# The order of all engines between the first loads and the attention heads of a hybrid decoder layer

## The chip, the cores and the metric

One Trainium2 chip, eight cores, one program on all of them. Each core computes 64 of the 512 rows of the output and reads all weights for itself. There is no exchange between cores. The metric is the time in microseconds of the slowest core.

## The reference

```python
hn = _modulate(_rmsnorm(h, norm_mix[l]), sh1, sc1)      # sh1.. = silu(c) @ w_ada + b_ada, six vectors
proj = hn @ w_in[l]                                     # u | q | k | v | qi | ki | wi
y_ssm = _s5_mixer(u, ...)                               # diagonal state space scan over 512 steps, gelu, gate
qr, kr = _rope(_rmsnorm(q, q_norm)), _rope(_rmsnorm(k, k_norm))
qir, kir = _rope(qi), _rope(ki)
y_attn = _dsa_mixer(qr, kr, v, qir, kir, wi)            # relu(qir.kir)*wi, top 128 keys, softmax
h = h + g1 * (concat(_rmsnorm(y_ssm), _rmsnorm(y_attn)) @ w_out[l])
hn2 = _modulate(_rmsnorm(h, norm_ffn[l]), sh2, sc2)
up = _causal_dwconv(hn2 @ w_up[l], conv_w, conv_b)      # width 3
h = h + g2 * ((gelu(gate) * val) @ w_down[l])
```

SEQ 512, D_MODEL 1024, 8 heads of 64, 32 groups of 16 channels and 64 states in the state space part, D_FF 2816. Everything is f32.

## The kernel before

It is written out by hand, one instruction list for each engine, with semaphores. The order in which an engine's code is written is the order in which it works; `wait_ge` blocks everything behind it on that engine.

**Stages.** (1) The core loads its 512 rows, normalizes them, transposes them and makes `hn_t`; in the same loop TensorE computes the columns of sh1 and sc1 (`first_mod`) and the product `u`. (2) VectorE meanwhile computes the rotary angles and the powers of the state space part, then the output weights `lag_w` (`output_weights`). (3) TensorE computes `qi`, `wi`, `ki` and the lag products (L1278), which go through `lags` and the DRAM tensor `lag_dram` to become the matrix `s5_m`. (4) From there to the heads: the four blocks of `k` (`window_product`, L1300), each read by ScalarE (`read_k`, with the squares for its norm) and rotated by GpSimd (`rotate`, L293 to L300); the chunk states (L1325), which VectorE scans in two halves (`scan`, L989 to L1008); eight index scores (L1336), a relu on ScalarE and a weighted sum on VectorE (`add_score`, L1018); 16 rounds of `top_k` (L1023, L1024); `y` of the state space part, q, v, the glu. (5) A loop over eight heads: TensorE makes logits (L1417), VectorE adds the mask and finds the maximum (L1061), ScalarE takes exp (L702), TensorE transposes. (6) Output projection, second norm, MLP (L1544, L1554 up, L1605 down).

**Late pieces.** Four of the six modulation vectors (shift 2, scale 2, gate 1, gate 2) are made by VectorE, in 16 pieces of 1 MB of `w_ada`. Piece i is loaded by SP into half i % 2 of `ada_ring`, once piece i-2 was used, and `late_ada(i)` on VectorE multiplies and adds it into `acc` (L895, L897: two instructions a piece). Pieces 0 to 3 make shift 2, 4 to 7 scale 2, 8 to 11 gate 1, 12 to 15 gate 2. The sums of shift 2 and scale 2 over partitions are eight transposes each on TensorE (into `MOD2_BANK`) and eight activations with an accumulator on ScalarE (L681).

**Loads.** SP issues nearly all of them (L313), in program order, and a wait for a slot, for piece i-2 or for an operand of a store holds all later loads back. ScalarE's queue issues a few small ones (positions, the state space inputs `s5_b` and `s5_c`, masks). Weights of 2 MB go through `RING`, which says which slot each takes.

```python
LATE_ADA_AT = {1: 10, 2: 11, 4: 12, 5: 13}     # in the loop over heads: after logits(h), which piece
```

Of the kernel before, what the change touches and what calls it, by code (L numbers as in the profile page):

```python
# [1709 lines left out]
```

## Time and profile before

| | us |
|---|---|
| median of three runs | 323.68 (323.34 to 333.99) |
| the profiled execution | 323.42 |
| its span, on the slowest core | 321.6 |
| spans of the other seven | 317.5 to 321.5 |

The span runs from the first to the last instruction of the slowest core; 1.8 us of the profiled execution lie around it. A row of a timeline gives start, busy time, engine, line and what it writes from what, and in brackets how long the engine stood idle before it and what ended the wait. PEld is TensorE's weight load, POOL is GpSimd, ACT ScalarE, DVE VectorE, SPq the queue of loads.

### The profile page before, as it was taken

The page shows a single profiled execution, that of the slowest core. Times are in us where ns is not written, and L with a number is a line of the kernel's source. Part 1 is how long each engine was busy: PE and PEld are TensorE (multiplying, and loading weights), DVE is VectorE, ACT ScalarE, POOL GpSimd, SP SyncE. Part 2 cuts the span into 40 slices and gives each one's busy share as a digit, 9 for nine tenths or more (in the row PEclk, how much of TensorE's full clock was granted, in tenths as well). Part 3 has the DMA queues.
Part 4 walks back from the last instruction along what each step waited for, and adds up shares of the span by engine and source line. Part 5 has one row for each costly group of instructions (what it writes and reads, how often), then busy time and mean ns, then how long its engine had stood idle before and what let it go on. Part 6 is the DMA issues. An engine that isn't in the chain of part 4 may idle for free.

```text
span 321.6 us, 6128 instructions; the slowest of 8 cores (317.5 to 321.6 us)
## 1 busy us (share of the span) xinstructions
PE 285.8 (89%) x2412; PEld 163.2 (51%) x2412; DVE 217.1 (67%) x512; ACT 113.7 (35%) x353; POOL 60.8 (19%) x90
## 2 busy tenths in 40 slices
PE   5479999999099949997999998899999999999990
PEld 5444444476064613453645343565565665666660
DVE  4668999999993899899999566856511514517210
ACT  3472444534830204521553442521250522526000
POOL 5009990000100136590912000000000000000000
PEclk9958999999758988995999999999999999999997
DMA  6989999959959598275599997699999999999001
GB/s 169 327 278 360 341 333 333 318 170 312 323 186 278 171 244 221 104 193 216 171 339 320 353 318 295 206 330 316 339 333 320 363 335 341 357 341 356 3 2 33
DMA packets 14018, 85.63 MB, mean 266 GB/s; under 512 B 2915, under 2 KB 3715, under 8 KB 6245
## 3 DMA queue, kind: packets, MB, share of 16 engines
q1 hardware_dynamic: 13205, 84.18, 79.7%
q10 hardware_dynamic: 784, 1.05, 1.1%
q8 instruction: 19, 0.31, 0.4%
q14 instruction: 10, 0.08, 0.1%
HBM read 83.28 MB, written 1.95 MB: 265 GB/s over the span
## 4 chain that ended last, share of the span: by engine, by line
PE 47%; DVE 28%; DMA 16%; SPq 3%; issue 3%; ACT 1%; DVEq 0%
PE bank L1544 12%; DMA ada_ring<-in_w_ada 9%; PE bank L1300 8%; PE bank L1554 6%; PE bank L1605 6%; DVE acc L897 4%; DMA stat<-in_pos_cols 4%; DMA r_x<-in_x_win 3%; SPq L313 3%; PE bank L1163 2%; PE bank L1242 2%; PE bank L1336 2%; PE bank L1363 2%; PE bank L1533 1%; PE bank L1460 1%
## 5 line engine op out<-in xcount | busy, mean ns | idle before, releaser
L1300 PE MATMUL bank<-ring,hn_t 128*128 128x512 f32 x128 | 61.1, 625 | 0.0
L1300 PEld LDWEIGHTS bank<-ring,hn_t 128*128 128x128 f32 x128 | 24.4, 199 | 34.3 <-issue 34.1
L897 DVE SCALAR_TENSOR_TENSOR acc<-ada_ring,silu_c,acc 128x1024 f32<-128x1024 f32 x28 | 38.5, 1375 | 2.9 <-DMA ada_ring<-in_w_ada 2.1
L1142 DVE SCALAR_TENSOR_TENSOR r_t<-bank,vec_cols,r_t 128x64 f32<-128x64 f32 x44 | 12.2, 277 | 39.2 <-ACT r_t L763 39.2
L1215 PE MATMUL bank<-ring,hn_t 128*128 128x512 f32 x64 | 31.6, 623 | 1.7 <-DMA ring<-in_w_in 1.7
L754 ACT ACTIVATE r_c<-bank 128x256 f32<-128x256 f32 x22 | 7.2, 378 | 35.0 <-PE bank L1533 22.5
L1544 PE MATMUL bank<-ring,r_p 128*64 128x256 f32 x160 | 18.5, 382 | 0.0
L1215 PEld LDWEIGHTS bank<-ring,hn_t 128*128 128x128 f32 x64 | 11.5, 199 | 12.0 <-issue 8.7
L1163 PEld LDWEIGHTS bank<-ident,r_x 128*128 128x128 f32 (+2 forms) x96 | 10.6, 174 | 10.9 <-issue 5.2
L1163 PE MATMUL bank<-ident,r_x 128*128 128x128 f32 (+2 forms) x96 | 13.2, 288 | 2.5 <-ACT r_x L702 2.0
L293 POOL TENSOR_TENSOR r_v<-r_v,r_rope 128x512 f32<-128x512 f32 x4 | 7.4, 1860 | 36.4 <-ACT r_v L647 36.3
L763 ACT ACTIVATE r_t<-bank,vec_cols 128x64 f32<-128x64 f32 x44 | 14.2, 407 | 0.0
L1544 PEld LDWEIGHTS bank<-ring,r_p 128*64 128x64 f32 x160 | 11.1, 137 | 5.5 <-issue 0.5
L1144 DVE SCALAR_TENSOR_TENSOR r_t<-bank,vec_cols,r_t 128x64 f32<-128x64 f32 x44 | 12.5, 284 | 1.6
L1182 PE MATMUL bank<-ring,tmp 128*32 128x256 f32 x128 | 9.5, 418 | 4.3 <-DMA ring<-in_w_ada 4.3
L1023 DVE MAX8 stat<-r_cc 66x8 f32<-66x512 f32 x16 | 11.1, 691 | 0.5
L1199 PE MATMUL bank<-ident 128*128 128x128 f32 x60 | 8.4, 310 | 3.3 <-POOL ident L438 3.3
L702 ACT ACTIVATE r_x<-r_x,stat 66x512 f32<-66x512 f32 x8 | 5.7, 717 | 14.3 <-DVE stat L1061 14.3
L1024 DVE MATCH_REPLACE8 r_cc<-stat,r_cc 66x512 f32<-66x512 f32 x16 | 10.8, 672 | 0.0
L1199 PEld LDWEIGHTS bank<-ident 128*128 128x128 f32 x60 | 8.2, 225 | 3.3 <-POOL ident L438 3.3
L1242 PE MATMUL bank<-ring,hn_t 128*64 128x256 f32 x64 | 9.8, 473 | 0.0
L1554 PE MATMUL bank<-ring,r_p 128*32 128x256 f32 x160 | 9.7, 382 | 0.0
(349 smaller groups left out, 556.8 us busy)
## 6 DMA issues: line engine op xcount, KB each, us to landing
ada_ring<-in_w_ada SPq DMA_DIRECT2D x16, 1024.0 KB, 9.5
ring<-in_w_up SPq DMA_DIRECT2D x10, 1024.0 KB, 17.5
ring<-in_w_in SPq DMA_DIRECT2D x9, 1024.0 KB, 13.2
ring<-in_w_ada SPq DMA_DIRECT2D x8, 1024.0 KB, 15.7
r_v<-in_w_up SPq DMA_DIRECT2D x2, 2048.0 KB, 19.2
r_x<-in_x_win SPq DMA_DIRECT2D x4, 512.0 KB, 8.3
r_x<-lag_dram SPq DMA_DIRECT2D x1, 2048.0 KB, 14.8
ring<-in_w_out SPq DMA_DIRECT2D x2, 1024.0 KB, 10.9
```

Source lines behind the costliest of these rows:

```text
L763: A.activation(conv[:, n % 2, b, :], bank[6 + n % 2][:, b * NQ + HALO:(b + 1) * NQ], ACT.Identity, scale=vec_cols[:, C_W2 + f:C_W2 + f + 1 ...
L897: ins = V.scalar_tensor_tensor(dst, rows[:, k, :], by, dst, ALU.mult, ALU.add)
L1142: link(V.scalar_tensor_tensor(dst, src[:, 1:OWN + 1], vec_cols[:, C_W1 + f:C_W1 + f + 1], dst, ALU.mult, ALU.add))
L1144: signal(V.scalar_tensor_tensor(dst, src[:, 0:OWN], vec_cols[:, C_W0 + f:C_W0 + f + 1], dst, ALU.mult, ALU.add), "conv_ready")
L1163: return T.matmul(dst, src, ident[at:at + n, at:at + n], is_transpose=True, start=True, stop=True)
L1199: T.matmul(bank[3][:, 0:P], ident[:], ident[:], start=True, stop=True)
L1215: ins = T.matmul(bank[t][:], hn_t[:, k, t * P:(t + 1) * P], w[:, k, :], start=(k == 0), stop=(k == KD - 1))
L1242: T.matmul(dst[OWN * nb:OWN * nb + OWN, 0:256], hn_t[:, k, SEQ - OWN:], wk[:, k, 256 * nb:256 * nb + 256], start=(k == 0), stop=(k == KD - 1))
L1300: ins = T.matmul(dst[:], hn_t[:, k, t * P:(t + 1) * P], wk[:, k, :], start=(k == 0), stop=(k == KD - 1))
L1544: ins = T.matmul(bank[n % 2][OWN * v:OWN * v + OWN, 0:256], hn2_t[:, k, HALO:], wk[:, k, 256 * v:256 * v + 256], start=(k == 0), stop=(k = ...
L1554: ins = T.matmul(bank[2 + n % 2][at:at + 32, 0:256], hn2_t[:, k, 0:32], wk[:, k, 256 * v:256 * v + 256], start=(k < 2), stop=(k >= KD - 2))
L1605: ins = T.matmul(bank[4 + piece][OWN * nb:OWN * nb + OWN, 0:256], ff_t[:, f, :], wk[:, i, at:at + 256], start=(f == 0), stop=(f == FT - 1))
```

## The change

**First loads.** The first two row blocks (of 128 rows) of the weights of `u` come one by one between the halves of `ada0` and `ada1`, in place of both behind `ada0`; the second has a semaphore of its own, `u_second`. The loads of `s5_b` and `s5_c` go from ScalarE's queue to SP's, behind `u`'s first half and behind its second; `d_eye` is loaded later, with the masks.

**Lag products to heads.** VectorE: directly behind `output_weights(1)` it copies `ki_cols`, rotates the index queries and keys and adds the skip term to the lags; the turns of the scan (L949 to L954) and late pieces 1 to 3 follow. The two scans are parted by four of the eight scores. Before the mask is ready (L1052) eight pieces were used (0 to 7) and not ten; the loop over heads takes pieces 8 to 13 behind heads 0, 1, 2, 4, 5, 6. TensorE: block 0 of k comes before the transposes of the index queries, block 1 before the first score; scores and k blocks use other banks. ScalarE reads the lags between the two halves of the grouping of u. SP: pieces 3 to 6 go behind the load of `s5_m`, with v and out0 among them; piece 9 and up1 go ahead of piece 10.

**Shift and scale 2.** Their transposes and sums leave the stretch before v and stand in the loop over heads, at its start and behind heads 2 (TensorE), and behind heads 1 and 4 (ScalarE).

**GpSimd.** Its list of instructions is the same before and after; it rotates each block of k when ScalarE has read it, and ScalarE now reads blocks 1 and 2 earlier in its list.

```diff
-LATE_ADA_AT = {1: 10, 2: 11, 4: 12, 5: 13}
+LATE_ADA_AT = {0: 8, 1: 9, 2: 10, 4: 11, 5: 12, 6: 13}
-MOD2_BANK = (3, 7, 4, 5)
+MOD2_BANK = (0, 1, 0, 1)
+K_IN_BANK = (0, 3, 0, 3)
+SCORE_BANK = (1, 2, 4, 5, 4, 5, 1, 2)
...
             half_load("ada0", w_ada[0][:, 0:4, :], 0)
+            load(w_u[:, 0:1, :], w_in[0][:, 0:1, :], "u_begun")
             half_load("ada0", w_ada[0][:, 4:8, :], 1)
-
-            load(unit("u", KD)[:, 0:2, :], w_in[0][:, 0:2, :], "u_begun")
-            load(unit("u", KD)[:, 2:4, :], w_in[0][:, 2:4, :], f"slot_loaded{SLOT_OF['u']}0")
-            ring_load("ada1", w_ada[1])
+            half_load("ada1", w_ada[1][:, 0:4, :], 0)
+            load(w_u[:, 1:2, :], w_in[0][:, 1:2, :], "u_second")
+            half_load("ada1", w_ada[1][:, 4:8, :], 1)
+            load(w_u[:, 2:4, :], w_in[0][:, 2:4, :], f"slot_loaded{SLOT_OF['u']}0")
+            load(s5_b, s5_inputs, "s5_b_loaded")
+            ring_load("ada2", w_ada[2])
             half_load("u", w_in[0][:, 4:8, :], 1)
-            ring_load("ada2", w_ada[2])
+            load(s5_c, s5_outputs, "s5_c_loaded")
...
             dve.wait_ge(S["x_zero"], 1)
-            scan(0)
-            scan(1)
-            late_ada(5)
...
-            for h in range(HEADS):
+            scan(0)
+            late_ada(2)
+            for h in range(4):
                 add_score(h)
-            late_ada(6)
-            late_ada(7)
-            top_k(2)
-            late_ada(8)
-            top_k(2)
+            scan(1)
+            for h in range(4, HEADS):
+                add_score(h)
+            late_ada(3)
+            late_ada(4)
+            top_k(4)
+            late_ada(5)
```

VectorE behind `output_weights(1)`: before, the last turn of the scan (L954), then the unit matrix for the skip term, and only then the copy of the index keys (L962).

```order
L953 TENSOR_TENSOR r_c<-r_p 128x1024
L954 TENSOR_TENSOR r_t<-r_t,r_c 128x1024 [waits dve_chain]
L958 TENSOR_REDUCE stat<-ident 128x16 [waits ident_ready,mask_d_loaded,turn_ready]
L959 TENSOR_TENSOR d_eye<-d_eye,stat 128x64 [waits dve_chain]
L962 COPY r_b<-bank 128x256 [waits ki_mm,dve_chain]
L964 TENSOR_SCALAR stat<-bank 66x8 [waits wi_mm,ki_cols_read]
```

After, at the same copy (now L957):

```order
L288 TENSOR_TENSOR r_l<-r_l,r_c 128x8x128 [waits dve_chain]
L957 COPY r_b<-bank 128x256 [waits ki_mm,lag_w_ready]
L959 TENSOR_SCALAR stat<-bank 66x8 [waits wi_mm,ki_cols_read]
L295 TENSOR_TENSOR r_d<-r_d,r_rope 128x256 [waits qi_read,wi_ready]
L299 TENSOR_TENSOR tmp<-r_d,r_rope 128x4x32 x2
L302 TENSOR_TENSOR r_d<-r_d,tmp 128x256 [waits dve_chain]
```

The copy now stands behind the last instruction of the output weights (L288, formerly L286); the six turns and two instructions of a late piece no longer stand between them.

SP's list from the load of q to that of out0, before:

```order
L313 DMA ring<-in_w_in 128x2048 [waits slot_used2]
L313 DMA ring<-in_w_in 128x2048
L313 DMA ada_ring<-in_w_ada 128x2048 [waits ada_used]
L313 DMA ring<-in_w_in 128x2048 [waits slot_used0]
L313 DMA ring<-in_w_in 128x2048
L313 DMA ada_ring<-in_w_ada 128x2048 [waits ada_used]
L313 DMA lag_dram<-up 16x8x64 [waits lag_d_added,zeros_stored]
L313 DMA lag_dram<-up 16x8x64 x7
L313 DMA bb_diag<-in_x_query 128x768 [waits lags_stored]
L313 DMA r_x<-lag_dram 128x1x4096 [waits u_t]
L313 DMA ada_ring<-in_w_ada 128x2048 [waits ada_used] x3
L313 DMA ring<-in_w_out 128x2048 [waits slot_used1]
```

After:

```order
L315 DMA ring<-in_w_in 128x2048 [waits slot_used2]
L315 DMA ring<-in_w_in 128x2048
L315 DMA lag_dram<-up 16x8x64 [waits lag_d_added,zeros_stored]
L315 DMA lag_dram<-up 16x8x64 x7
L315 DMA bb_diag<-in_x_query 128x768 [waits lags_stored]
L315 DMA r_x<-lag_dram 128x1x4096 [waits u_t]
L315 DMA ada_ring<-in_w_ada 128x2048 [waits ada_used] x2
L315 DMA ring<-in_w_in 128x2048 [waits slot_used0]
L315 DMA ring<-in_w_in 128x2048
L315 DMA ring<-in_w_out 128x2048 [waits slot_used1]
L315 DMA ring<-in_w_out 128x2048
L315 DMA ada_ring<-in_w_ada 128x2048 [waits ada_used] x2
```

The stores of the lags and the load of `s5_m` (r_x<-lag_dram) moved ahead of v (slot 0) and of two late pieces.

SP's list from out1 to the loads of the MLP, before:

```order
L313 DMA ada_ring<-in_w_ada 128x2048 [waits ada_used]
L313 DMA r_l<-in_w_out 128x4096 [waits y_mm]
L313 DMA ring<-in_w_up 128x2048 [waits slot_used2]
L313 DMA ring<-in_w_up 128x2048
L313 DMA s_x<-in_b_ada 64x512 x4
L313 DMA bb_diag<-in_b_ada 32x256 x4
L313 DMA ada_ring<-in_w_ada 128x2048 [waits ada_used] x2
L313 DMA r_v<-in_w_up 128x4096 [waits k_turned]
L313 DMA ada_ring<-in_w_ada 128x2048 [waits ada_used] x4
L313 DMA ring<-in_w_up 128x2048 [waits slot_used0]
```

After:

```order
L315 DMA ada_ring<-in_w_ada 128x2048 [waits ada_used] x2
L315 DMA r_l<-in_w_out 128x4096 [waits y_mm]
L315 DMA ring<-in_w_up 128x2048 [waits slot_used2]
L315 DMA ring<-in_w_up 128x2048
L315 DMA s_x<-in_b_ada 64x512 x4
L315 DMA bb_diag<-in_b_ada 32x256 x4
L315 DMA ada_ring<-in_w_ada 128x2048 [waits ada_used]
L315 DMA r_v<-in_w_up 128x4096 [waits k_turned]
L315 DMA ada_ring<-in_w_ada 128x2048 [waits ada_used] x6
L315 DMA ring<-in_w_up 128x2048 [waits slot_used0]
```

Pieces 7 and 8 (before: 9) stand ahead of out1 and up0, piece 9 (before: 10 and 11) between them and up1 (r_v<-in_w_up), and six pieces (before: four) behind up1.

## Rows read from the trace of the kernel before

**Rows 1.** The chain that ended last, in order of time: start, length, what.

```profile
163.83 18.91 DMA ada_ring<-in_w_ada
...
188.73 10.10 DMA ada_ring<-in_w_ada
```

**Rows 2.** Timeline of VectorE from the mask to head 7.

```profile
176.61 0.69 DVE L1052 SCALAR_TENSOR_TENSOR r_cc<-masks,r_cc 66x512 f32<-66x512 f32 x1
179.99 0.69 DVE L1061 CUSTOM_DVE_ANT_0 r_x<-bank,r_cc 66x512 f32<-66x512 f32 x1 [2.69 <-PE bank L1417]
...
182.85 2.61 DVE L897 SCALAR_TENSOR_TENSOR acc<-ada_ring,silu_c,acc 128x1024 f32<-128x1024 f32 x2 [0.95 <-DMA ada_ring<-in_w_ada]
...
194.91 0.75 DVE L895 TENSOR_SCALAR acc<-ada_ring,silu_c 128x1024 f32<-128x1024 f32 x1 [4.73 <-DMA ada_ring<-in_w_ada]
...
198.85 2.61 DVE L897 SCALAR_TENSOR_TENSOR acc<-ada_ring,silu_c,acc 128x1024 f32<-128x1024 f32 x2 [1.14 <-DMA ada_ring<-in_w_ada]
...
202.11 0.68 DVE L1061 CUSTOM_DVE_ANT_0 r_x<-bank,r_cc 66x512 f32<-66x512 f32 x1
```

**Rows 3.** Timeline of VectorE from 24 to 89 us.

```profile
24.27 0.17 DVE L902 CAST stat<-stat 128x6 f32<-128x6 int32 x1 [1.83 <-DMA stat<-in_pos_cols]
...
73.59 1.23 DVE L286 TENSOR_TENSOR r_l<-r_l,r_c 128x1024 f32<-128x1024 f32 x1
...
83.54 1.22 DVE L954 TENSOR_TENSOR r_t<-r_t,r_c 128x1024 f32<-128x1024 f32 x1
...
86.05 0.42 DVE L962 COPY r_b<-bank 128x256 f32<-128x256 f32 x1
...
88.62 0.29 DVE L300 TENSOR_TENSOR r_d<-r_d,tmp 128x128 f32<-128x128 f32 x1
```

**Rows 4.** Timeline of VectorE from the keys to the scores.

```profile
98.43 0.75 DVE L895 TENSOR_SCALAR acc<-ada_ring,silu_c 128x1024 f32<-128x1024 f32 x1 [0.92 <-DMA ada_ring<-in_w_ada]
...
105.63 0.69 DVE L989 TENSOR_TENSOR r_u<-bank,r_t 128x512 f32<-128x512 f32 x1 [5.13 <-PE bank L1325]
...
111.85 1.12 DVE L1003 TENSOR_TENSOR s_x<-r_u,r_t 128x72 f32<-128x72 f32 x1
...
122.09 0.23 DVE L1003 TENSOR_TENSOR s_x<-r_u,r_t 128x72 f32<-128x72 f32 x1
...
130.85 3.09 DVE L1018 SCALAR_TENSOR_TENSOR r_cc<-bank,stat,r_cc 66x512 f32<-66x512 f32 x4 [1.03 <-ACT bank L652]
```

**Rows 5.** Timeline of TensorE: the first u product, ki, and the wait behind the lag products.

```profile
23.56 3.57 PE L1215 MATMUL bank<-ring,hn_t 128*128 128x512 f32 x4 [1.70 <-DMA ring<-in_w_in]
...
72.33 3.67 PE L1265 MATMUL bank<-hn_t,tail_w 128*64 128x256 f32 x32
...
86.53 0.69 PE L1163 MATMUL bank<-ident,r_b 128*128 128x128 f32 x2 [6.74 <-DVE r_b L962]
```

**Rows 6.** Stretches: length, busy of the engines, TensorE's clock, DMA share, GB/s.

```profile
149.00:196.00 47.00, 47.00 (x230) 22.54 (x227) 36.55 (x85) 18.85 (x72) 10.49 (x15) 0.96 0.86 286
205.00:297.00 92.00, 90.92 (x1031) 57.67 (x1031) 41.08 (x147) 30.82 (x100) 0.00 (x0) 1.00 0.98 336
```

**Rows 7.** Timeline of ScalarE: grouping of u, half of the state weights, the lags.

```profile
76.60 7.73 ACT L610 ACTIVATE r_x<-r_x 64x2048 f32<-64x2048 f32 x2 [4.70 <-DMA r_x<-u_dram]
84.36 2.07 ACT L565 ACTIVATE r_v<-bank 128x512 f32<-128x512 f32 x4
86.29 0.63 ACT L615 ACTIVATE up<-bank 128x512 f32<-128x512 f32 x1
```

**Rows 8.** Timeline of GpSimd: the first instruction on block 0 of k.

```profile
111.02 1.86 POOL L293 TENSOR_TENSOR r_v<-r_v,r_rope 128x512 f32<-128x512 f32 x1 [24.90 <-ACT r_v L647]
```

**Rows 9.** The page's costliest groups: the two instructions of a top-k round; busy, mean ns | idle.

```profile
L1023 DVE MAX8 stat<-r_cc 66x8 f32<-66x512 f32 x16 | 11.1, 691 | 0.5
...
L1024 DVE MATCH_REPLACE8 r_cc<-stat,r_cc 66x512 f32<-66x512 f32 x16 | 10.8, 672 | 0.0
```

**Rows 10.** The page's DMA issues: median us from issue to landing last.

```profile
ada_ring<-in_w_ada SPq DMA_DIRECT2D x16, 1024.0 KB, 9.5
```

More of the change, by code:

```diff
@@ L598, in _ @@
                     load(masks[:], masks_in, "mask_d_loaded")
+                    load(d_eye[:], s5_skip, "mask_d_loaded")
             for t in range(TT):
@@ L607, in _, with group_u @@
             act.wait_ge(S["u_loaded"], 16)
-            for i in range(2):
+            def group_u(i):
                 gs = slice(GP * i, GP * (i + 1))
@@ L674, in read_values, with sum_mod2 @@
                 A.activation(v_tok[:, t, :], bank[V_BANK[t]][:], ACT.Copy).then_inc(S["v_tok_read"], 1)
-            for v in range(2):
+            def sum_mod2(v):
                 act.wait_ge(S["mod2_turned"], v + 1)
@@ L941, in _ @@
             link(output_weights(V, link, 1, vt_part), "lag_w_ready")
-            late_ada(1)
+            dve.wait_ge(S["ki_mm"], 1)
+            link(V.tensor_copy(ki_cols, bank[2][:, 0:SEQ // 2]), "ki_cols_read")
+            dve.wait_ge(S["wi_mm"], 1)
+            link(V.tensor_scalar(wi, bank[1][0:NQ, 0:HEADS], WI_SCALE, None, ALU.mult), "wi_ready")
+            dve.wait_ge(S["qi_read"], 1)
+            link(rotate_queries(V, link, tmp, 0), "qi_rot")
+            dve.wait_ge(S["mask_d_loaded"], 32)
+            dve.wait_ge(S["ident_ready"], 1)
+            link(V.tensor_reduce(eye, ident[:].rearrange("p (a h) -> p h a", h=CH), AX, ALU.add))
+            link(V.tensor_tensor(d_eye[:], d_eye[:], eye.unsqueeze(1).broadcast_to([P, 4, CH]), ALU.mult))
+            dve.wait_ge(S["lags_read"], 1)
+            signal(V.tensor_tensor(lags[:, 0], lags[:, 0], d_eye[:], ALU.add), "lag_d_added")
+            dve.wait_ge(S["ki_tok_t"], 1)
+            for t in range(TT):
+                at = SEQ // 2 + P * (t % 2) + HD * (t // 2)
+                link(rotate(V, link, bank[2][:, at:at + HD], ki_rot[:, t, 0, :], tmp, 0, t, 1))
+            link(V.tensor_copy(ki_rot[:, :, 1, :], ki_rot[:, :, 0, :]), "ki_rot_ready")
             dve.wait_ge(S["sin_ready"], 4)
@@ L1301, in window_product @@
                 return ins
+            pe.wait_ge(S["qi_read"], 1)
+            window_product(bank[0], "k", 0).then_inc(S["k_mm"], 1)
+            pe.wait_ge(S["qi_rot"], 1)
+            pe.wait_ge(S["wi_ready"], 1)
+            for c in range(3):
+                ins = flip(bank[1][:, P * c:P * c + P], rot_q[:, P * c:P * c + P])
+            ins.then_inc(S["qi_turned"], 1)
+            pe.wait_ge(S["ki_rot_ready"], 1)
+            for t in range(TT):
+                ins = flip(bank[2][:, t * P:(t + 1) * P], ki_rot[:, t].rearrange("p a d -> p (a d)"))
+            ins.then_inc(S["ki_turned"], 1)
             pe.wait_ge(S["u_grouped"], 2)
@@ L1407, in _, with turn_mod2 @@
             ins.then_inc(S["glu_mm"], 1)
+            def turn_mod2(v):
+                for k in range(KD):
+                    ins = flip(bank[MOD2_BANK[2 * v + k // 4]][:, k % 4 * P:(k % 4 + 1) * P], acc[:, v, k * P:(k + 1) * P])
+                ins.then_inc(S["mod2_turned"], 1)
+            pe.wait_ge(S["ada_used"], 4)
+            pe.wait_ge(S["v_tok_read"], 2)
+            turn_mod2(0)
             def logits(h):
```

146 lines of the change are left out of this document (62 added, 84 removed).

## The prediction

> **What bounds the kernel now.** I read the chain that ended last first. In its middle stand two loads of late pieces, 18.91 and 10.10 us [rows 1]. VectorE waited for them inside the loop over heads, and head 7's instruction (L1061) ends at 202.79 [rows 2]; the output projection and the MLP follow as one block. Then I read VectorE's timeline backwards from there, since the chain goes through VectorE's list most of the way. From the output weights (end 74.82 [rows 3]) to the mask (L1052, end 177.30 [rows 2]) VectorE works nearly without a break. Its waits are three: 0.92 for a late piece, 5.13 for the chunk states and 1.03 for a relu, 7.1 us together [rows 4]. The states are late because of VectorE itself: at 84.76 it still computes the turns of the scan [rows 3] while TensorE, done with the lag products, stands idle 6.74 us for a copy of ki of 0.42 us that is queued behind them [rows 3, 5]. From the mask to head 7 there are 25.5 us with four more waits, 2.69 for TensorE's first logits and 0.95, 4.73 and 1.14 for pieces [rows 2], 9.5 us. So what counts is VectorE's list from 74.8 to 202.8, and behind the mask the loads it waits for. From 205 to 297 TensorE is busy 90.92 of 92 us, with the DMA engines at a share of 0.98 and 336 GB/s [rows 6].
>
> **The change part by part, on VectorE's list.**
>
> First loads. TensorE's first product of u waited 1.70 us for its rows, which lay behind all of ada0 [rows 5]. Now the first block lies ahead of ada0's second half, so this wait goes; what follows it on TensorE is without a break up to ki, so ki (end 76.0 [rows 5]) and u come 1.7 us earlier. The positions wait on ScalarE's queue no longer behind `s5_b`; VectorE waited 1.83 us for them [rows 3]. It can win 0 to 1.8 by that. I take 0.6, since what VectorE multiplies next comes from GpSimd, which gains less. It turns out below that this term is taken back.
>
> ki and the lags first. The copy of ki now comes right behind the output weights, at 74.2 in place of 86.05, with ki done at 74.3. It and the rotation of the index queries take 2.9 (86.05 to 88.91), the two instructions of the skip term 1.3 (84.76 to 86.05) [rows 3]: VectorE stands at 78.5 and waits for the lags. ScalarE began grouping u at 76.60, now 1.7 earlier at 74.9; half of 7.73 us, the state weights of 2.07 and the lags of 0.63 [rows 7] end at 81.6. That is a **new wait of 3.1 us**, with the turns and piece 1 queued behind it. It swallows VectorE's earlier start: ScalarE decides here. Rotated keys, turns and piece 1 follow, and the first scan can begin near 95 instead of 105.63.
>
> Is TensorE there in time? Before, it needed from 86.53 to at most 105.6 for the work up to the first states [rows 4, 5], 19.1 us, block 0 of k at a lower clock and a wait for the index queries included. The same work now begins at 78.1, behind the lag products (79.8 less 1.7): by the 19.1 the states come at 97.2, without the wait and with a warm clock some us sooner, and VectorE needs them at 95. I take **all three waits as gone, minus 7.1** (at worst 2.2 of it comes back); the relu's too, because the scores lie further ahead of VectorE.
>
> Pieces moved. Ten pieces stood before the mask, now eight. A piece costs 2.61 us [rows 2], so **minus 5.2**, paid again behind the mask. The three short instructions of shift 2 move as well and I count them at nothing.
>
> Contention with GpSimd. While GpSimd rotated block 0 of k from 111.02 [rows 8], the short L1003 on VectorE took 1.12 us; the same instruction in the second scan took 0.23 [rows 4]. In the new order block 0 is read when the states are done, again on top of the first scan, and block 2 is read about when the fourth score is added, on top of the second scan, which had been free of it. Two or three more instructions stretched by 0.9: I take **plus 2.0**, and as bounds 0 and 5.6, three whole instructions of 1.86 [rows 8].
> [...]
>
> The mask is then ready at 177.3 - 0.6 - 7.1 - 5.2 + 3.1 + 2.0 = **169.5**. The wait of 2.69 us for TensorE at head 0 goes too. Both scans took from 105.63 to about 123 [rows 4]; with piece 2 and four scores (3.09 [rows 4]) between them they are done near 119, 4 us earlier than before, ahead of all that TensorE does from y to the logits, and the 16 transposes that stood ahead of v are gone. The mask comes 7.8 us earlier, so this is the closest race: if TensorE gains only those 4 us and a little, up to 2.5 us of wait come back.
>
> Behind the mask, VectorE and the loads take turns. Piece 8 is issued when piece 6 was used. From there to the mask lie nine rounds of 1.36 us busy (691 and 672 ns [rows 9]), some 1.5 with gaps, a piece, a norm and the two mask instructions, near 20 us: issue at 149.6. Behind it in the queue lie out1, up0 and the gate rows, with it 5.9 MB, at 336 GB/s 17.6 us. Piece 9 (issued 160.7) lands at 170.3, up1 (2.1 MB, 6.2 us) at 176.5, piece 10 (issued 172.8) at 179.6. On VectorE: head 0 ends at 170.2, piece 8 172.8, head 1 and the gate 174.1, piece 9 176.7, head 2 177.4; **wait 2.2**; piece 10 182.2, heads 3 and 4 183.6, piece 11 (landed 182.7) 186.2, head 5 186.9. Pieces 12 and 13 are issued at 182.2 and 186.2 into an empty queue. They need between 3.1 us (the bytes) and 9.5 (the median [rows 10]); I take 5, nearer to the first since nothing lies ahead of them: **waits of 0.3 and 0.7**. Piece 12 189.8, head 6 190.5, piece 13 193.8, head 7 **194.5**.
>
> The sums of shift and scale 2 in the loop are 16 transposes on TensorE and 16 short activations on ScalarE; both wait for VectorE at these heads, and piece 12 hides them. Without that cover they would cost a few us.
>
> The rest of the span hangs on head 7: its loads (up2 onward) are issued when piece 13 and the probabilities are done, both earlier by as much. The MLP keeps its length, as TensorE stays busy in it [rows 6]. End: 321.6 - (202.8 - 194.5) = 313.3 of span, with the 1.8 us around it **315.1**. The profiled execution took 323.42, 0.26 below the median of 323.68, so the median moves by the same 8.3 us, 2.6%.
>
> **Rivals.**
>
> *The late pieces land late.* For it speaks that the median of such a load is 9.5 us [rows 10], that up1 now stands ahead of six pieces in place of four, and that six pieces stand in the loop, each holding back the heads behind it. If pieces 10 to 13 all take 9.5 us from issue, they are used at 184.9, 188.9, 197.0 and 201.0, and head 7 ends at 201.7: 322.3 us. Against it: the 9.5 contains 149 to 196 with the DMA engines at 0.86 [rows 6], and part of that load is now earlier.
>
> *Slower, by one load.* If piece 10 takes 18.91 us and pieces 12 and 13 10.10 [rows 1], piece 10 lands at 191.7, piece 12 at 204.4, piece 13 at 208.4, and head 7 ends at 211.7: 332.3 us. With 10.10 for the last two it is slower than before from the point where piece 10 lands later than 182.8, 10 us behind its issue. The 18.91 lay behind out1, up0 and the gate rows, issued just ahead of it; those are now issued 20 us ahead of piece 10, and only up1 and what is left of them lie before it.
>
> *GpSimd holds VectorE* for the full 5.6 us: 318.7 us. For it: every block of k now falls on two-input work. Against it: only 0.9 was seen for an instruction.
> [...]
>
> *Better than that.* No contention (minus 2.0) and no waits for pieces (minus 3.2): 309.9 us. It needs DMA queues that are empty when piece 10 is issued.
>
> *The change doesn't do what it says.* GpSimd's list is the same in both kernels, so the rotation "once read" is only a matter of when ScalarE reads. If ScalarE's lags or block 0 of k decide, VectorE's waits come back under other names: about 321.
>
> **How the numbers follow.** Forecast 0.60, of which 0.03 lies above 317; better 0.18; GpSimd 0.08; late pieces 0.09; slower 0.03; not as said 0.02. The likeliest is the first, 315.1. The range takes in the bounds of contention and of the pieces: 308.5 to 321.5 leaves out the slow one, most of the late pieces and a little of the best. Two per cent, about what a measurement of this kernel can tell from no change, is 6.5 us: faster than 317.2 in 0.57 + 0.18 = 0.75, slower than 330.2 in 0.03, between in 0.22.
>
> **What the profile after would show.** TensorE idle behind the lag products under 2 us in place of 6.74. VectorE waiting near 79 for ScalarE's lags, about 3 us, then no wait over 1 us up to the mask. L1003's counterpart stretched in both scans. The mask ready at 169 to 170. A wait of about 2 us for piece 10, none over 1 for the others; head 7 done at 194 to 195. The prediction is wrong if VectorE waits again for states or relus, if pieces 10 to 13 cost over 6 us of waiting, or if TensorE waits for weights in the MLP.

## The result, and where the gain went

The changed kernel took **325.66 us** (median of 20 runs), the kernel before 324.75 beside it (20 runs): ratio **1.0058, 95% interval 1.0035 to 1.0081**. The forecast was 315.1, faster, with a range of 308.5 to 321.5. The time lies outside the range, and on the other side of no change: a small loss, clear of noise. The profiled execution took 325.61 us. "Step factors" below is VectorE's first product with them (L266 now); each milestone is the median of all eight cores of one profiled execution. In some runs a few cores had a lower granted clock (0.87 to 0.88 on cores 2 to 5 in the profiled run of e7_pieces_back) and took longer: the ratios leave such runs out (so they are not quotients of the medians given), e7_pieces_back and e8_after_again had too few others for a ratio, and the milestones of the former are medians of cores 0, 1, 6 and 7.

| milestone, us | before | changed |
|---|---|---|
| step factors begin | 38.9 | 40.6 |
| copy of ki | 85.5 | 76.1 |
| lags added to | 93.7 | 84.3 |
| first scan begins | 104.6 | 98.2 |
| last score added | 132.9 | 125.7 |
| mask ready | 176.0 | 173.9 |
| head 7's instruction ends | 200.1 | 202.1 |
| from there to the core's end | 119.2 | 118.8 |

So 7.2 us had been won up to the scores. At the mask 2.1 of them were left, and at head 7 none, minus 2.0. What follows head 7 kept its length, so the place is between 126 and 202 us. Before that, the first row shows a loss of 1.7 us right at the start.

The chain of waits on the slowest core (4) names what stands there. Columns: start, length, what.

```profile
4.63 17.17 DMA ring<-in_w_ada
...
64.11 5.34 DMA u_dram<-r_x
69.47 7.90 DMA r_x<-u_dram
77.38 3.96 ACT r_x L614
...
128.05 12.95 DMA ada_ring<-in_w_ada
...
177.29 11.56 DMA ada_ring<-in_w_ada
```

There are four loads: ada0's second half, u's way through DRAM and back, a late piece ahead of the mask (piece 5), and one behind it (piece 10). In [rows 1], the middle of the chain before, two late pieces stood. I go through the four in order, on core 4, the slowest. L908 and L910 are the two instructions of a late piece (formerly L895 and L897).

**Start.** TensorE, then VectorE:

```profile
21.94 1.94 PE L1190 MATMUL bank<-ring,tmp 128*32 128x256 f32 x16 [2.08 <-DMA ring<-in_w_ada]
23.80 2.57 PE L1225 MATMUL bank<-ring,hn_t 128*128 128x512 f32 x4
```
```profile
23.88 0.17 DVE L915 CAST stat<-stat 128x6 f32<-128x6 int32 x1 [1.78 <-DMA stat<-in_pos_cols]
...
40.50 1.27 DVE L266 TENSOR_TENSOR r_u<-r_bb,power 128x1024 f32<-128x1024 f32 x1 [3.23 <-POOL r_bb L492]
...
75.85 0.42 DVE L957 COPY r_b<-bank 128x256 f32<-128x256 f32 x1
...
84.03 0.22 DVE L969 TENSOR_TENSOR up<-up,d_eye 128x64 f32<-128x64 f32 x1 [4.64 <-ACT up L621]
...
94.65 3.26 DVE L910 SCALAR_TENSOR_TENSOR acc<-ada_ring,silu_c,acc 128x1024 f32<-128x1024 f32 x2
97.94 0.69 DVE L998 TENSOR_TENSOR r_u<-bank,r_t 128x512 f32<-128x512 f32 x1
```

The wait of u's product [rows 5] has become a wait of 2.08 us for ada0. u's product itself begins at 23.80 instead of 23.56, and the wait for the positions [rows 3] is still 1.78. VectorE now waits 3.23 us for GpSimd and starts later; in the kernel before it had no such wait. The copy of ki comes where the forecast had it, less that delay. The wait at the lags is 4.64 us and ends at 84.03, where I had 3.1 and 81.6.

**The lags.** ScalarE:

```profile
70.65 0.49 ACT L609 ACTIVATE r_d<-bank 128x384 f32<-128x384 f32 x1 [4.63 <-PE bank L1256]
77.38 3.96 ACT L614 ACTIVATE r_x<-r_x 64x2048 f32<-64x2048 f32 x1 [6.24 <-DMA r_x<-u_dram]
81.37 2.06 ACT L567 ACTIVATE r_v<-bank 128x512 f32<-128x512 f32 x4
83.30 0.63 ACT L621 ACTIVATE up<-bank 128x512 f32<-128x512 f32 x1
```

ScalarE begins grouping u (L614) at 77.38, 2.5 us later than I had assumed, and the lags (L621), which TensorE had ready at 79, are queued behind it.

**The loads of late pieces.** VectorE, and below it SyncE's queue. There a row of several loads starts with the issue of the first, and a long length holds waits between them:

```profile
141.10 1.28 DVE L910 SCALAR_TENSOR_TENSOR acc<-ada_ring,silu_c,acc 128x1024 f32<-128x1024 f32 x1 [3.68 <-DMA ada_ring<-in_w_ada]
...
173.85 0.69 DVE L1056 SCALAR_TENSOR_TENSOR r_cc<-masks,r_cc 66x512 f32<-66x512 f32 x1
174.58 0.69 DVE L1065 CUSTOM_DVE_ANT_0 r_x<-bank,r_cc 66x512 f32<-66x512 f32 x1
...
179.11 2.60 DVE L910 SCALAR_TENSOR_TENSOR acc<-ada_ring,silu_c,acc 128x1024 f32<-128x1024 f32 x2 [0.52 <-DMA ada_ring<-in_w_ada]
...
188.87 2.60 DVE L910 SCALAR_TENSOR_TENSOR acc<-ada_ring,silu_c,acc 128x1024 f32<-128x1024 f32 x2 [6.42 <-DMA ada_ring<-in_w_ada]
...
197.89 0.75 DVE L908 TENSOR_SCALAR acc<-ada_ring,silu_c 128x1024 f32<-128x1024 f32 x1 [1.35 <-DMA ada_ring<-in_w_ada]
...
204.37 0.69 DVE L1065 CUSTOM_DVE_ANT_0 r_x<-bank,r_cc 66x512 f32<-66x512 f32 x1
```
```profile
97.94 14.21 SPq L315 DMA_DIRECT2D ada_ring<-in_w_ada  x2
112.20 0.91 SPq L315 DMA_DIRECT2D ring<-in_w_in  x2
126.73 0.80 SPq L315 DMA_DIRECT2D ring<-in_w_out  x2
128.05 3.69 SPq L315 DMA_DIRECT2D ada_ring<-in_w_ada  x2
...
144.39 9.70 SPq L315 DMA_DIRECT2D ada_ring<-in_w_ada  x2
154.14 0.43 SPq L315 DMA_DIRECT2D r_l<-in_w_out  x1
...
165.85 0.35 SPq L315 DMA_DIRECT2D ada_ring<-in_w_ada  x1
166.24 0.56 SPq L315 DMA_DIRECT2D r_v<-in_w_up  x1
177.29 27.41 SPq L315 DMA_DIRECT2D ada_ring<-in_w_ada  x6
```

Piece 5 was issued at 128.05, when piece 3 had been used, and landed 12.95 us later. Right ahead of it in the queue lies out0 (2.1 MB), which was held until 126.73 and landed at 137.8; v had landed at 122.9. Piece 10 was issued at 177.29 and used at 188.87, 11.6 us later; up1 (2.1 MB) had been issued at 166.24 and landed at 185.7, 19.5 us later. TensorE's gaps have a price of their own: behind each of them its products take 3.6 us once, at a granted clock of 0.54, in place of 1.98 at 1.00 (1 is 2.4 GHz, 0.5 is 1.2). Between the mask and head 7 the granted clock was 0.82 in the median of the cores, 0.98 before. Yet VectorE hardly waited for TensorE there: not at all in the median, 1.25 us on core 4.

```profile
178.71 3.62 PE L1304 MATMUL bank<-ring,hn_t 128*128 128x512 f32 x4
...
183.50 1.98 PE L1304 MATMUL bank<-ring,hn_t 128*128 128x512 f32 x4
...
193.11 0.70 PE L1171 MATMUL bank<-ident,r_x 66*128 66x66 f32 x4 [3.63 <-ACT r_x L711]
...
195.64 3.68 PE L1304 MATMUL bank<-ring,hn_t 128*128 128x512 f32 x4
```

What I had promised to look for: TensorE's 6.74 us [rows 5] are gone (1.37 us for the weights of k are left), the waits for states and relu [rows 4] are gone, and so is head 0's [rows 2]. But the mask is ready at 174.5 and not at 169 to 170, and one of the marks for a wrong forecast is there: the pieces 10 to 13 cost over 6 us of waiting (6.42 + 1.35 + 0.33 = 8.1; with 0.52 for piece 9 it is 8.6).

### The profile page after: what moved, and what is told of

Read it like the earlier page. It is cut to its first block, busy times and chain, and to the rows that moved or that the text cites. A ratio compares the mean times of both kernels' runs of the same rounds, so it can differ in the third digit from the quotient of the medians.

```text
span 323.8 us, 6129 instructions; the slowest of 8 cores (314.7 to 323.8 us)
## 1 busy us (share of the span) xinstructions
PE 286.2 (88%) x2412; PEld 162.4 (50%) x2412; DVE 215.6 (67%) x512; ACT 114.4 (35%) x353; POOL 62.0 (19%) x90
## 4 chain that ended last, share of the span: by engine, by line
PE 48%; DVE 27%; DMA 17%; ACT 3%; issue 2%; SPq 1%; DVEq 0%
PE bank L1562 12%; PE bank L1225 9%; DMA ada_ring<-in_w_ada 8%; DVE acc L910 7%; PE bank L1572 6%; PE bank L1623 6%; DMA ring<-in_w_ada 5%; PE bank L1304 3%; DVE r_cc L1028 3%; DVE stat L1027 3%; PE bank L1171 2%; PE bank L1190 2%; DMA r_x<-u_dram 2%; DVE r_cc L1022 2%; DMA u_dram<-r_x 2%
## 5 line engine op out<-in xcount | busy, mean ns | idle before, releaser
L910 DVE SCALAR_TENSOR_TENSOR acc<-ada_ring,silu_c,acc 128x1024 f32<-128x1024 f32 x28 | 37.2, 1327 | 11.8 <-DMA ada_ring<-in_w_ada 11.0
L1150 DVE SCALAR_TENSOR_TENSOR r_t<-bank,vec_cols,r_t 128x64 f32<-128x64 f32 x44 | 12.2, 277 | 39.2 <-ACT r_t L776 39.2
L1171 PE MATMUL bank<-ident,r_x 128*128 128x128 f32 (+2 forms) x96 | 12.2, 266 | 12.7 <-ACT r_x L711 12.7
L1171 PEld LDWEIGHTS bank<-ident,r_x 128*128 128x128 f32 (+2 forms) x96 | 9.8, 156 | 22.0 <-ACT r_x L711 14.3
L1190 PE MATMUL bank<-ring,tmp 128*32 128x256 f32 x128 | 10.3, 447 | 5.2 <-DMA ring<-in_w_ada 5.2
L1207 PE MATMUL bank<-ident 128*128 128x128 f32 x60 | 9.2, 329 | 3.3 <-POOL ident L444 3.3
L1207 PEld LDWEIGHTS bank<-ident 128*128 128x128 f32 x60 | 9.0, 243 | 3.3 <-POOL ident L444 3.3
L508 POOL COPY r_c<-s_p 128x1024 f32<-128x1024 f32 x1 | 2.1, 2085 | 44.5 <-DVE r_t L986 44.5
L614 ACT ACTIVATE r_x<-r_x 64x2048 f32<-64x2048 f32 x2 | 7.9, 3942 | 6.3 <-DMA r_x<-u_dram 6.2
L1190 PEld LDWEIGHTS bank<-ring,tmp 128*32 128x32 f32 x128 | 3.9, 121 | 12.1 <-issue 11.1
```

The costliest lines, as they stand in the source:

```text
L910: ins = V.scalar_tensor_tensor(dst, rows[:, k, :], by, dst, ALU.mult, ALU.add)
L1171: return T.matmul(dst, src, ident[at:at + n, at:at + n], is_transpose=True, start=True, stop=True)
L1190: ins = T.matmul(bank[6][32 * (i % 4):32 * (i % 4) + 32, 0:256], silu_wide[:, i, :], rows[:, i, :], start=(i < 4), stop=(i >= 4))
L1207: T.matmul(bank[3][:, 0:P], ident[:], ident[:], start=True, stop=True)
```

## Experiments

Theory 1: the gains are real and are given back through loads. Rivals: the first loads cost nothing; VectorE's own list, GpSimd's contention or TensorE's clock in the heads take the gain.

| kernel | ratio to before (95%) | step factors | lags | first scan | mask | head 7 |
|---|---|---|---|---|---|---|
| e1_first_only | 1.0021 (0.9978 to 1.0065) | 40.4 | 95.2 | 106.4 | 177.9 | 203.5 |
| e2_first_undone | 0.9935 (0.9889 to 0.9980) | 39.0 | 82.2 | 96.2 | 171.0 | 199.4 |
| e3_up1_late | 0.9948 (0.9909 to 0.9987) | 40.5 | 83.1 | 97.0 | 173.3 | 198.6 |
| e4_mid_loads | 1.0003 (0.9966 to 1.0040) | 40.9 | 83.2 | 97.1 | 170.2 | 201.7 |
| e5_three_loads | 0.9968 (0.9935 to 1.0002) | 39.3 | 84.4 | 98.4 | 171.7 | 199.3 |
| e6_scan_free | 0.9935 (0.9883 to 0.9988) | 39.0 | 84.2 | 98.1 | 170.3 | 197.1 |
| e7_pieces_back | none | 39.2 | 84.7 | 98.6 | 181.6 | 205.0 |
| e8_after_again | none | 40.6 | 86.0 | 99.9 | 175.8 | 204.3 |
| e9_lags_first | 0.9896 (0.9840 to 0.9953) | 40.0 | 79.7 | 95.0 | 170.0 | 198.4 |
| e10_all | **0.9716 (0.9676 to 0.9756)** | 38.6 | 79.8 | 94.2 | 166.9 | 193.7 |
| e11_small_pieces | 0.9765 (0.9717 to 0.9813) | 39.9 | 83.4 | 97.3 | 171.0 | 193.3 |
| e12_ki_early | 0.9951 (0.9914 to 0.9988) | 38.7 | 94.8 | 101.5 | 174.7 | 198.3 |

Kernels 1 to 4 and 9 to 12 ran on one chip, 5 to 8 on another; the kernel before took 329.09, 325.68 and 329.55 us beside them (medians). A ratio compares with the kernel before on the same chip. The milestones of the kernel before and of the changed one come from a set of runs with 324.75 us, so across sets a milestone can differ by some us without an edit (e1_first_only has head 7 at 203.5 with a ratio of 1.0021).

**The first loads.** In the kernel before, and taken back in the changed one:

```diff
+load(w_u[:, 0:1, :], w_in[0][:, 0:1, :], "u_begun")
 half_load("ada0", w_ada[0][:, 4:8, :], 1)
+half_load("ada1", ...); load(w_u[:, 1:2, :], ...); ...
```

> The kernel before with the new order of the first loads alone. Theory 1 (the gains of the other order are given back through loads): it is slower than before by 0.5 to 1.5 us, ratio 1.002 to 1.005, because ada0's second half lands about 2 us later, the first modulation sums end later and VectorE's first product with the step factors starts near 40.5 in place of 39.0 (medians of the cores); the copy of ki stays near 85.5 to 86.5. Rival (the loads cost nothing, VectorE and TensorE give the time back): same time, 0.998 to 1.001, and no later start of that product. What I forecast at the outset was a gain of 0.6 us, ratio 0.998.

> The changed kernel with the first loads in the order of before. Theory 1: VectorE's first product with the step factors back at 39.0 in place of 40.5, the scan about 1 us earlier (97.3 in place of 98.3, median of the cores), head 7's end 1 to 2 us earlier, ratio to before 0.998 to 1.003 where the whole change gave 1.006. Rival (only the later stages count, and VectorE stands at waits for loads anyway): head 7 and the time stay, ratio 1.004 to 1.008.

Alone they gave 1.0021, and an interval that holds no change, so this ratio decides nothing; but the step factors begin 1.5 us later, as expected. Taken back, the changed kernel goes to 0.9935, faster than before with an interval clear of 1 and better than I expected, and each milestone of the table moves by 1.6 to 2.9 us. The second half of ada0 landed at 22.1 us in the changed kernel and 21.8 in e1, at 19.3 before and 19.2 in e2 (medians of the cores). With both kernels together the rival of "no cost" fell, and so did my own 0.6 us of gain.

**The order of up1 and the late pieces.**

```diff
-late_ada(9); ring_load("up1", w_up[1]); late_ada(10..15)
+late_ada(9..13); ring_load("up1", w_up[1]); late_ada(14); late_ada(15)
```

> The changed kernel with up1 (2.1 MB) issued behind late piece 13 in place of ahead of piece 10. Theory 1: the wait of 4 to 6 us for piece 10 in the heads goes, waits for pieces behind the mask fall from about 7.2 to under 3 us (median of the cores), head 7 ends near 198 in place of 202, ratio to before 0.990 to 0.997; up1 is needed only by the MLP, from 205 on, and has time. Rival (the loads wait on the DMA engines as a whole, which are full): piece 10 lands no earlier, or the wait comes back at up1 in the MLP, ratio 1.003 to 1.008.

VectorE in the heads, core 0 of this kernel:

```profile
182.34 2.60 DVE L909 SCALAR_TENSOR_TENSOR acc<-ada_ring,silu_c,acc 128x1024 f32<-128x1024 f32 x2 [0.73 <-DMA ada_ring<-in_w_ada]
...
197.44 2.60 DVE L909 SCALAR_TENSOR_TENSOR acc<-ada_ring,silu_c,acc 128x1024 f32<-128x1024 f32 x2 [2.81 <-DMA ada_ring<-in_w_ada]
...
206.67 2.61 DVE L909 SCALAR_TENSOR_TENSOR acc<-ada_ring,silu_c,acc 128x1024 f32<-128x1024 f32 x2 [3.02 <-DMA ada_ring<-in_w_ada]
```

VectorE waits 0.73 us for piece 10 instead of 6.42 (core 4 of the changed kernel; 5.35 on core 0), and now 2.81 for piece 13. From mask to head 7 it takes 25.3 us (173.3 to 198.6) instead of 28.2, waits for loads fell from 7.2 to 3.6 (I had said under 3), and the ratio is where theory 1 had it. The rival is right in one point: the load behind up1 is now piece 14, and VectorE waits for it behind head 7, 3.02 us here and 1.5 to 3.5 on the eight cores, where the changed kernel waits for none. From head 7 to the core's end it takes 121.8 us, 118.8 in the changed kernel. How much of these 3 us is piece 14 I can't tell: the granted clock there is also lower, 0.96 beside 0.98, and e9_lags_first, with the loads of the changed kernel, has 121.0 at 0.96.

**Pieces 4 and 5 ahead of v and out0.**

```diff
-late_ada(3); late_ada(4); ring_load("v", ...); ring_load("out0", ...); late_ada(5)
+late_ada(3); ring_load("v", ...); late_ada(4); late_ada(5); ring_load("out0", ...)
```

> The changed kernel with late pieces 4 and 5 issued ahead of the two 1 to 2 MB loads v and out0 where they stand behind them. Theory 1: the wait for piece 5 (3.68 us on the slowest core, 0.9 in the median of the cores) goes, the mask comes 1 to 3 us earlier on the late cores; time 0.5 to 3 us shorter, ratio to before 0.997 to 1.004. Rival (v is then late for ScalarE's reads and TensorE's values, and the logits or head 0 wait instead): the mask is earlier, head 7 is not, ratio 1.004 to 1.010.

Both happened. No core waited for a piece ahead of the mask any more, which is ready 3.7 us earlier; but from mask to head 7 it took 31.5 us, and only 0.4 arrived at head 7. Piece 10 waits behind up1 all the same: waits for pieces behind the mask are 7.6 us (7.2 in the changed kernel), and waits for TensorE, none in the changed kernel in the median, are 2.5, most of them at head 6. The rival's own cause, a wait at head 0, is there on two cores only (0.97 and 0.65 us). So the milestones go as the rival had it, mostly by another cause; the ratio lies in theory 1's range.

**All three, and anchors.** e5_three_loads is the sum of the last three edits. e6_scan_free, e7_pieces_back are edits of it, e8_after_again is the changed kernel.

```diff
 pool.wait_ge(S["k_read"], t + 1)
+if t == 0: pool.wait_ge(S["state_ready"], 2)     # e6
```
```diff
-late_ada(7); top_k(5)
+late_ada(7); top_k(2); late_ada(8); top_k(3); late_ada(9)     # e7
-LATE_ADA_AT = {0: 8, 1: 9, 2: 10, 4: 11, 5: 12, 6: 13}
+LATE_ADA_AT = {1: 10, 2: 11, 4: 12, 5: 13}
```

> The changed kernel with three orders of loads altered together: the first loads as before, pieces 4 and 5 ahead of v and out0, up1 behind piece 13. Theory 1: the three costs add, since they lie one behind the other on VectorE's list: 1.2%, 0.6% and 1.1% below the changed kernel's 1.006, so ratio to before 0.973 to 0.983 (about what I had forecast for the change, 0.974); mask at 168 to 170 and head 7's end at 194 to 197 (medians of the cores). Rival (each order only moves the wait to the next load, since what counts is the bytes): the gains don't add, ratio 0.988 to 0.995, the best of the single ones.

> The changed kernel once more, on the chip of the three others: 1.003 to 1.009 of before, if the first measurement holds on another chip; it is the anchor for the other three.

The anchor e8_after_again came out slower than expected, by two runs only: their median is 329.56 us beside 325.12 for the kernel before, 1.4% above, without an interval. e5's is 324.27, 1.6% below the anchor, where the single edits would sum to 2.9%; against the changed kernel's first ratio of 1.0058 it would be 0.9%, less than e2 alone. So the three don't add up, and the ratio of 0.9968 misses theory 1's range and lies above the rival's too. A part stands in the table: the lags came at 84.4 in e5 and 86.0 in the anchor instead of 82.2 to 84.3, as u was back from DRAM at 77.8 and 79.3, where e2 had it at 75.5 (medians). Why, I can't tell, and waits for pieces behind the mask are still 5.1 us.

> e5_three_loads with GpSimd's rotation of k held until both scans are done. Here GpSimd's rotation ran beside the first scan, whose instructions took 11.25 us, and those of the second, beside which it ran for a short time or not at all, took 7.24. If GpSimd is what stretches them, the first scan takes 7.3 to 8.5 us, scores and mask come 2.5 to 4 us earlier, ratio 0.007 to 0.012 below that of e5_three_loads, unless late pieces then wait for their loads by as much. Rival: the stretch comes from something else, or returns in the scores and the rounds of MAX8, and the mask stays within 1 us.

The first scan, core 6, e5_three_loads and then e6_scan_free:

```profile
98.69 0.68 DVE L998 TENSOR_TENSOR r_u<-bank,r_t 128x512 f32<-128x512 f32 x1
...
100.02 1.76 DVE L1000 TENSOR_TENSOR r_u<-r_u 128x512 f32<-128x512 f32 x1
101.81 2.17 DVE L1002 TENSOR_TENSOR_SCAN r_u<-r_c,r_u 128x512 f32<-128x512 f32 x1
```
```profile
102.20 0.68 DVE L1002 TENSOR_TENSOR r_u<-r_u 128x512 f32<-128x512 f32 x1
102.92 1.22 DVE L1004 TENSOR_TENSOR_SCAN r_u<-r_c,r_u 128x512 f32<-128x512 f32 x1
...
122.63 4.31 DVE L909 SCALAR_TENSOR_TENSOR acc<-ada_ring,silu_c,acc 128x1024 f32<-128x1024 f32 x2
```

Lines of the two kernels differ by two: L1000 in the first is L1002 in the second. GpSimd is what stretches: 1.76 becomes 0.68, 2.17 becomes 1.22, and the scores are done 4.2 us earlier. But at the mask 1.4 are left. The rotation now lies on pieces 3 to 5 and the norm of k; two multiplications of a piece take 4.31 us, 2.61 where they are undisturbed. Both theories were half right; the time difference of 0.3%, less than the 0.7% expected, is inside the intervals.

> e5_three_loads with late pieces 8 and 9 ahead of the mask, as in the kernel before, and pieces 10 to 13 between heads as before. If a piece costs the same wherever it stands and up1 no longer holds piece 10, head 7 ends within 1 us of e5_three_loads and the ratio is within 0.003 of it, with the mask 5 us later. If six pieces between heads cost waits that four would not, it is faster by 1 to 3 us (0.003 to 0.009 lower). If the earlier mask gained something of its own, it is slower by as much.

This was slower by far more than expected: mask 10 us later than in e5 (its cores 0, 1, 6, 7 had 171.7), head 7 5.1 us later (199.9 on these cores of e5). Two pieces are 5.2, and a wait of 3.0 to 6.2 for piece 9 came on top. Behind the mask half of it comes back, since there is no wait for a load any more (6.0 us in e5). The heads show why no more does: VectorE waits 7.8 us for TensorE instead. VectorE and TensorE, core 7:

```profile
188.84 0.69 DVE L1065 CUSTOM_DVE_ANT_0 r_x<-bank,r_cc 66x512 f32<-66x512 f32 x1 [1.67 <-PE bank L1428]
...
191.91 0.69 DVE L1065 CUSTOM_DVE_ANT_0 r_x<-bank,r_cc 66x512 f32<-66x512 f32 x1 [2.37 <-PE bank L1428]
```
```profile
194.45 0.41 PE L1171 MATMUL bank<-ident,r_x 66*128 66x66 f32 x4
194.79 1.07 PE L1428 MATMUL bank<-r_t,q_t 64*66 64x512 f32 x2
195.79 1.98 PE L1302 MATMUL bank<-ring,hn_t 128*128 128x512 f32 x4
197.61 0.41 PE L1171 MATMUL bank<-ident,r_x 66*128 66x66 f32 x4
```

TensorE needs 3.16 us from head to head (194.45 to 197.61). A head with a piece is 0.69 + 2.60 on VectorE: a piece between heads lies almost wholly beside TensorE, a piece ahead of the mask beside nothing that VectorE would wait for.

**The lags ahead of u's groups, and everything together.**

```diff
-act.wait_ge(S["u_loaded"], 16); group_u(0)
 read_v(1); act.wait_ge(S["lag_mm"], 1); A.activation(lags...)
+act.wait_ge(S["u_loaded"], 16); group_u(0)
 group_u(1)
```

> The changed kernel with ScalarE reading the state weights and the lags ahead of the first half of u's groups, for which it waits 6.2 us until u is back from DRAM (read at 77.38, lags read at 83.9 on the slowest core). If VectorE's wait at the lags is the way of u through DRAM, it goes: the lags are added at 79 to 80.5 in place of 84.3 (medians of the cores), the first scan begins at 93.5 to 95 in place of 98.2 (TensorE had the first states ready near 93), the mask comes 3 to 4.5 us earlier. Since the loads behind it are issued as before, I expect a part of that to be taken back by pieces 5 and 10: ratio 0.003 to 0.010 below the changed kernel's 1.006, so 0.996 to 1.003. Rival (TensorE or ScalarE decide, not u's way): the scan waits for the states and begins at 97 or later; ratio 1.004 to 1.008.

```profile
76.97 2.07 ACT L567 ACTIVATE r_v<-bank 128x512 f32<-128x512 f32 x4 [4.73 <-PE bank L1170]
80.20 0.60 ACT L618 ACTIVATE up<-bank 128x512 f32<-128x512 f32 x1 [1.16 <-PE bank L1287]
80.82 7.66 ACT L612 ACTIVATE r_x<-r_x 64x2048 f32<-64x2048 f32 x2
```

On this core (7) ScalarE reads the lags while u is still on its way, and u's grouping waits for no load any more. The lags come at 79.7 instead of 84.3, the mask 3.9 us earlier, and the ratio of 0.9896 is below the 0.996 to 1.003 that I expected. VectorE's wait at the lags was u's way through DRAM.

> e6_scan_free (first loads as before, pieces 4 and 5 ahead of v and out0, up1 behind piece 13, GpSimd's rotation behind both scans), and the lags ahead of u's groups as in e9_lags_first. e6_scan_free gave 0.9935; if the lags give 3 to 4 us at the mask and half to all of it arrives at head 7, the ratio is 0.982 to 0.989. If the loads behind the mask take it back, 0.990 to 0.995, with waits for pieces behind the mask over 7 us in place of 5.7.

e10_all is e6_scan_free with the same edit. It is **2.8% faster than the kernel before**, more than the 1.1 to 1.8% expected, and the version that beats both. From mask to head 7 it takes 26.8 us, with waits of 3.9 for pieces. Here too VectorE waits for piece 14 behind head 7, 2.1 to 4.2 us, and from head 7 to the end it takes 121.7.

**Fewer bytes.**

```diff
+rows = 1 if i >= 3 else 4
-load(ada_ring[...], w_ada[4 + i // 2][:, 4 * (i % 2):4 * (i % 2) + 4, :], ...)
+load(ada_ring[...][:, 0:rows, :], w_ada[4 + i // 2][:, 4 * (i % 2):4 * (i % 2) + rows, :], ...)
```

> The changed kernel with a quarter of the bytes in the loads of the late pieces 3 to 15 (only the first of four row blocks is loaded, VectorE multiplies whole pieces all the same, what it finds in the rest is old, so shifts, scales and gates are not the reference's). It leaves out 13 times 0.8 MB. If the loads of pieces are where the change's gain went, waits for pieces fall to under 1.5 us, the mask comes at 170 to 171.5, head 7 ends at 194 to 196 (I had forecast 169.5 and 194.5) and the ratio is 0.970 to 0.985. Rival (VectorE's own list, contention or TensorE's clock in the heads): the waits go but others take their place, head 7 at 199 or later, ratio above 0.990.

This is the test of theory 1 as a whole: same instructions, same order, only three quarters of the bytes of pieces 3 to 15 left out, so its output is not the reference's. Waits for loads behind the mask fall from 7.2 to 0.5 us, head 7 ends at 193.3 (expected 194 to 196), and the ratio is 0.9765, where I had forecast 0.974 for the change. It shows that the bytes are needed for the loss; it doesn't part their order from their amount, which e3 and e4 do. TensorE takes the place of the loads in part (2.5 us of waits behind the mask), not of the gain. Not all of the 8.8 us at head 7 reach the end: from there it takes 122.0 us, at a granted clock of 0.95. Core 2, the slowest:

```profile
182.25 0.69 DVE L1066 CUSTOM_DVE_ANT_0 r_x<-bank,r_cc 66x512 f32<-66x512 f32 x1 [1.64 <-PE bank L1431]
182.87 2.59 DVE L911 SCALAR_TENSOR_TENSOR acc<-ada_ring,silu_c,acc 128x1024 f32<-128x1024 f32 x2
```

**One part of the order alone.** In the kernel before, the copy of ki, the index heads' weights and the rotated index queries go right behind the output weights.

```diff
 link(output_weights(V, link, 1, vt_part), "lag_w_ready")
+link(V.tensor_copy(ki_cols, ...)); link(V.tensor_scalar(wi, ...)); link(rotate_queries(...))
 late_ada(1)
```

> The kernel before with one edit: the copy of ki, the weights of the index heads and the rotation of the index queries stand right behind the output weights on VectorE, ahead of piece 1 and the turns. TensorE's 6.74 us idle behind the lag products go, the first states come some 7 us earlier than 105.5, so VectorE's wait of 5.13 us for them goes: the first scan begins at 99.5 to 101 in place of 104.6 (medians of the cores) and the mask comes 4 to 5 us earlier, 171 to 172. If that arrives at head 7, the ratio is 0.984 to 0.990; if the loads of late pieces take it back, the mask is earlier by 1 to 4 us, head 7 by less than 2, ratio 0.994 to 1.001.

The scan begins 3.1 us earlier, less than expected: core 5 still waits for the states, 2.18 us where [rows 4] had 5.13. The mask is 1.3 and head 7 1.9 us earlier, ratio 0.9951: the new place of these instructions gains, but little.

```profile
104.10 0.69 DVE L989 TENSOR_TENSOR r_u<-bank,r_t 128x512 f32<-128x512 f32 x1 [2.18 <-PE bank L1325]
```

## Why the prediction was wrong, step by step

It was wrong in four terms, all of them arrivals of loads; the steps that rest on instructions held within 1.6 us. On core 4 against the forecast:

| step | forecast | measured | difference |
|---|---|---|---|
| first scan begins | 95 | 97.94 | +2.9 |
| scan to mask, without waits for pieces | 74.5 | 76.60 - 3.68 = 72.9 | -1.6 |
| wait for a piece ahead of the mask | 0 | 3.68 | +3.7 |
| mask to head 7, without waits for pieces | 21.8 | 30.5 - 8.6 = 21.9 | +0.1 |
| waits for pieces behind the mask | 3.2 | 8.6 | +5.4 |
| sum at head 7 | 194.5 | 205.06 | +10.5 |

The execution took 325.61 us, 10.5 above 315.1: nothing else is missing.

**"VectorE start -0.6" and "1.7 us earlier"** failed, the first in its sign. I asked what the moved block wins (TensorE's first product of u), and not who waits for the half load that it was put ahead of. ada0's second half came 2 us later on the slowest core (21.8 in place of 19.8) and 2.8 in the median, and behind it stand TensorE's first sums, ScalarE's reading of them, GpSimd and VectorE's step factors (+1.7). e1 and e2 show it.

**"A new wait of 3.1 us"**: the mechanism was right, the term was 4.64 and began late. I moved ScalarE's start of the grouping by the 1.7 that TensorE should gain. But it hangs on two transfers in a row, 5.34 and 7.90 us. In [rows 7] the wait for them was hidden by VectorE's own list; in the new order it stands on the path, and VectorE inherits its spread. e9 shows that it was this transfer.

**"All three waits as gone, minus 7.1"**: states and relus went. The first, for a piece, came back as another of 3.68: I placed the moved pieces on VectorE, and not in SyncE's queue, where piece 5 now lands behind out0. e4 removes it. On most cores it is small, 0.9 us in the median.

**"Wait 2.2, then 0.3 and 0.7"** is the largest miss. Piece 10 was issued at 177.29 (forecast 172.8) and took 11.6 us (forecast 6.8). 4.5 us of it are the delays above, 4.8 the queue: I let up1 land at 176.5, some 16 us behind its issue, but it took 19.5 and landed at 185.7, and piece 10, issued behind it, landed at 188.8. In all, waits for pieces behind the mask are 8.6 us where the sum has 3.2. e3 settles it: up1 behind the pieces, and the wait for piece 10 is 0.73; a wait for piece 14, behind head 7, comes in. The rival "the late pieces land late" had this mechanism and stopped at 322.3 us with a chance of 0.09. The point that I gave for a loss, piece 10 later than 10 us behind its issue, is passed here with 11.6.

**"Minus 5.2, paid again behind the mask"** was right for this kernel: without waits for pieces, mask to head 7 took 21.9 us where I had 21.8. What I didn't see is that the payment falls away when the loads are in time, as a piece between heads then lies beside TensorE's 3.16 us a head. Mask to head 7 takes 22.3 us with six pieces between heads (e11) and 23.4 with four (e7), both with 0.5 us or less of waiting for loads.

**"Plus 2.0" for GpSimd** was about right in its size, and by luck in its parts: the first scan took 11.25 us instead of 10.24, and piece 1 3.26 instead of 2.61, together 1.7 up to the second scan. The second scan, where I had expected some, took 7.24 as before, and piece 1 was stretched by a copy of GpSimd's and not by the rotation: it takes 3.26 in e6 too, where that copy alone stands beside it. The Trainium skill ("SBUF — State Buffer", section "Who interferes with whom") says that a VectorE instruction with two SBUF inputs contends with a GpSimd instruction that reads SBUF. The trace agrees: of the scan's instructions those that read a PSUM bank kept their 0.68 us beside the rotation, and those that were stretched, from 0.68 to 1.76 and from 1.22 to 2.17 (e6 and e5), read SBUF alone; others of that kind beside them kept their time. But one tensor input is no safety, as this line of the changed kernel shows, beside the rotation of the last block of k; the same instruction takes 0.75 elsewhere:

```profile
128.06 1.65 DVE L908 TENSOR_SCALAR acc<-ada_ring,silu_c 128x1024 f32<-128x1024 f32 x1
```

My upper bound for the term, three whole GpSimd instructions, was 5.6 us; the 1.7 stays well below it.

## What to carry to other kernels

When an order changes, follow the loads with the same care as the instructions: for every load that is moved or newly has something ahead of it in its queue, write down when it is issued, what lies before it, and who waits for it. Where a wait is taken off the path, the next thing queued behind the same engine is often a transfer that was hidden till then; look for what can be read while it is on its way. Extra work is cheapest beside the engine that paces a loop (here 3.16 us a head), and only while its data is early.

## What I had not expected of the hardware

The same transfer pair (u to DRAM and back) let the lags be read between 82.2 and 86.0 us in kernels whose instructions ahead of it were the same or nearly so; no run separates its cause. And a 1 MB load that is issued 11 us behind a 2 MB one cost 6.42 us of waiting, and 0.73 with that one behind it, while the next 1 MB load behind it then cost 3.02.
